# The first projection of a two-block model: twelve of its units, instead of six, begin with the lower half of X

## The diff under test

`W_IN_HALVED` goes from 6 to 12. The twelve units can't keep a bank each, so they alternate between banks 0 and 1: after a unit's lower half ScalarE copies the partial sum to its place in `proj` (SBUF), and after its upper half, which starts a new sum in PSUM, VectorE adds the bank to `proj`. VectorE, not ScalarE, also copies the nine units that aren't halved. Groups 2 and 3 of `w_ada` are spread over 48 slots instead of 24, and the tables of the later groups, of attention and of the recurrence are moved to later slots.

```diff
-W_IN_HALVED, W_IN_BANK = 6, (2, 3, 4, 5, 0, 1)
+W_IN_HALVED = 12
...
-        self.ada_at, self.columns_at = {}, {4 * W_IN_HALVED - 9: 2, 4 * W_IN_HALVED - 1: 3}
+        self.ada_at, self.columns_at = {}, {2 * W_IN_HALVED + 2: 2, 4 * W_IN_HALVED - 1: 3}
         for step in range(2 * KT, 4 * KT):
-            self.ada_at.setdefault((step - 2 * KT) * 3 // 4, []).append(step)
+            self.ada_at.setdefault((step - 2 * KT) * 3 // 2, []).append(step)
         step = 4 * KT
-        for slots in (range(26, 104, 4), range(104, 168, 8), range(170, 264, 5), range(264, 330, 3), range(330, 411, 3),
+        for slots in (range(50, 128, 4), range(128, 192, 7), range(192, 290, 5), range(290, 330, 2), range(330, 411, 3),
...
     for half in range(2):
         for c in range(n):
+            if half and c < 2:
+                pe.wait_ge(k["w_in_lower"], n - 1 + c)
+            elif c >= 2:
+                pe.wait_ge(k["w_in_evicted" if half else "w_in_lower"], c - 1)
             for q in range(4):
                 pe.wait_ge(k["operand_made"], 4 * half + q + 1)
                 kt = 8 * half + 2 * q
-                pe_products(k, 4 * (n * half + c) + q, lambda j: k.b(W_IN_BANK[c], S, j * S), lambda i: k.ah[:, i, 0:S],
-                            lambda i: k.al[:, i, 0:S], (kt, kt + 1), lambda j, i: kt == 0 and i == 0 and j == 0,
-                            lambda j, i: kt == 14 and i == 1)
+                pe_products(k, 4 * (n * half + c) + q, lambda j: k.b(c % 2, S, j * S), lambda i: k.ah[:, i, 0:S],
+                            lambda i: k.al[:, i, 0:S], (kt, kt + 1), lambda j, i: q == 0 and i == 0 and j == 0,
+                            lambda j, i: q == 3 and i == 1)
...
-A1_ROPE = (32, 41, 44, 47, 51)
-A1 = 47
-A1_GAP = 10
-HG = (104, 184)
+A1_ROPE = (56, 65, 68, 71, 75)
+A1 = 71
+A1_GAP = 9
+HG = (125, 205)
...
 def act_w_in(k):
...
-        if s >= 4 * n and s % 4 == 3:
+        if s < 4 * n and s % 4 == 3:
+            c = s // 4
             k.act.wait_ge(k["eighth_multiplied"], s + 1)
-            evict(s // 4 - n, W_IN_BANK[s // 4 - n])
+            k.act.e.activation(w_in_tiles(k, c), k.b(c % 2, 512), ACT.Copy).then_inc(k["w_in_lower"], 1)
     for c in range(n, 21):
         act_unit(k, c)
-        evict(c, c % 2)
+
+
+def w_in_tiles(k, c):
+    t0 = 2 * W_IN_ORDER[c]
+    return flat(k.proj[:, t0:t0 + 2, :])
...
 def dve_w_in(k):
+    dve, n = k.dve, W_IN_HALVED
     for s in range(8 * 21):
-        if s == 4 * W_IN_HALVED:
+        if s == 4 * n:
             dve_first_mods(k, 1)
             dve_operand(k, 0, 0, k.rs, k.scale1, k.mod[:, 0:16], S, range(8, KT))
         dve_slot(k, s)
+        c = s // 4 - n if s < 8 * n else s // 8
+        if s >= 4 * n and (s % 4 if s < 8 * n else s % 8) == (3 if s < 8 * n else 7):
+            dve.wait_ge(k["eighth_multiplied"], s + 1)
+            if c < n:
+                dve.wait_ge(k["w_in_lower"], c + 1)
+                m = dve.e.tensor_tensor(w_in_tiles(k, c), w_in_tiles(k, c), k.b(c % 2, 512), ALU.add)
+            else:
+                m = dve.e.tensor_copy(w_in_tiles(k, c), k.b(c % 2, 512))
+            m.then_inc(k["w_in_evicted"], 1)
```

More of the change, by code:

```diff
@@ L961, in scores @@
             pe.wait_ge(k["vv_made"], 3 * h + 3)
-            pe.wait_ge(k["head_roots_made"], h) if h else None
+            pe.wait_ge(k["head_roots_made"], 4 + h) if h else None
         if c == 4:
@@ L1114, in act_w_in @@
 def act_w_in(k):
-    def evict(c, b):
-        t0 = 2 * W_IN_ORDER[c]
-        k.act.e.activation(flat(k.proj[:, t0:t0 + 2, :]), k.b(b, 512), ACT.Copy).then_inc(k["w_in_evicted"], 1)
     n = W_IN_HALVED
@@ L1397, in key_root @@
         act.e.activation(k.rsh[:, :, :], k.rsh[:, :, :], ACT.Sqrt, bias=k.col[:, 0:1],
-                         scale=1.0 / P).then_inc(k["k_root_made"], 1)
+                         scale=1.0 / P).then_inc(k["head_roots_made"], 1)
     def query_root(g):
@@ L2080, in key_recip @@
     def key_recip(p, j):
-        dve.wait_ge(k["k_root_made"], p + 1)
+        dve.wait_ge(k["head_roots_made"], p + 1)
         k.key_recip = dve.step(dve.e.reciprocal(k.rsh[:, j, :], k.rsh[:, j, :]))
@@ L2241, in recip @@
     def recip(h):
-        dve.wait_ge(k["head_roots_made"], h + 1)
+        dve.wait_ge(k["head_roots_made"], 4 + h + 1)
         k.recip3 = dve.step(dve.e.reciprocal(proj[:, 2 * h, 0:S], proj[:, 2 * h, 0:S]))
```

## The program it belongs to

```python
mod = (c @ w_ada[l] + b_ada[l])[:, None, :]          # 2048 x 12288
shift1, scale1, gate1, shift2, scale2, gate2 = jnp.split(mod, N_MOD, axis=-1)

h = rmsnorm(x, g_pre_mix[l]) * (1.0 + scale1) + shift1
proj = h @ w_in[l]                                    # the first projection
q_a, k_a, v_a, q_h, f_h, i_h, g_h, gate_a, gate_h = jnp.split(proj, splits, axis=-1)
# then: windowed attention on q_a, k_a, v_a; a gated recurrence on q_h, f_h, i_h;
# their projections, merged by the two gates; w_out; a feed-forward; and a second block
```

## Where the time went without the edit

| | |
|---|---|
| time, median of 3 runs | 2603.48 us (2603.37 to 2607.73) |
| the profiled execution's own time | 2607.73 us |
| its span | 2606.4 us |
| mean granted clock of TensorE | 0.976 of full speed |
| busy: PE, PEld | 2465.9 us (95%), 2275.5 us (87%) |
| busy: DVE, ACT, POOL | 1748.0 us (67%), 1336.2 us (51%), 236.0 us (9%) |
| moved by DMA | 493.14 MB, mean 189 GB/s |
| the chain that ended last | PE 80%, DVE 10%, ACT 5%, DMA 3% |

### Profiler output for the unedited kernel

One profiled execution on the slowest core, in us unless ns is written; L12 is line 12 of the kernel. 1 busy time (PEld: TensorE's weight loads), 2 busy tenths in 40 slices (PEclk: granted clock), 3 DMA queues, 4 the chain that ended last, 5 costly groups with the idle time before them and its releaser, 6 DMA issues.

```text
span 2606.4 us, 42702 instructions
## 1 busy us (share of the span) xinstructions
PE 2465.9 (95%) x17695; PEld 2275.5 (87%) x17695; DVE 1748.0 (67%) x2801; ACT 1336.2 (51%) x2372; POOL 236.0 (9%) x247
## 2 busy tenths in 40 slices
PE   3779999899998999999999998999999999999999
PEld 2679899899997788888888887988888989989999
DVE  6867666777887776567666667665655565665664
ACT  2335556555444555455544555555565554644454
POOL 0001120210002000000000003111110020121100
PEclk7889999999999999999999998999999999999999
DMA  9966656569996687678656763433334534444462
GB/s 320 384 232 194 194 187 202 187 202 302 295 297 189 177 243 212 193 222 242 190 184 190 194 188 124 157 114 124 116 118 135 173 113 146 146 130 128 136 190 98
DMA packets 506591, 493.14 MB, mean 189 GB/s; under 512 B 15063, under 2 KB 480366, under 8 KB 506126
## 3 DMA queue, kind: packets, MB, share of 16 engines
q1 hardware_dynamic: 506398, 490.42, 60.3%
HBM read 488.28 MB, written 2.10 MB: 188 GB/s over the span
## 4 chain that ended last, share of the span: by engine, by line
PE 80%; DVE 10%; ACT 5%; DMA 3%; issue 2%; POOL 1%; SPq 0%; DVEq 0%; ACTq 0%
PE bank L474 19%; PE bank L457 15%; PE bank L459 14%; PE bank L458 14%; PE bank L476 10%; DVE acc L1627 2%; DVE wl L1597 2%; DMA araw<-in_w_ada_dram 2%; ACT wh L1043 1%; PE bank L880 1%; PE bank L977 1%; PE bank L854 1%; PE bank L650 1%; PE bank L437 1%; DVE t L1970 1%
## 5 line engine op out<-in xcount | busy, mean ns | idle before, releaser
L1597 DVE TENSOR_TENSOR wl<-wraw,wh 128x512 fp32r<-128x512 f32 x1464 | 1039.5, 716 | 784.9 <-ACT wh L1043 781.1
L1043 ACT ACTIVATE wh<-wraw 128x512 fp32r<-128x512 f32 x1464 | 917.9, 630 | 1150.9 <-PE bank L459 758.3
L457 PE MATMUL bank<-ah,wh 128*128 128x256 f32 (+1 forms) x3488 | 1029.7, 295 | 24.6 <-DVE wl L1597 14.4
L459 PE MATMUL bank<-ah,wl 128*128 128x256 f32 (+1 forms) x3488 | 997.6, 286 | 0.0
L458 PE MATMUL bank<-al,wh 128*128 128x256 f32 (+1 forms) x3488 | 994.9, 285 | 0.0
L457 PEld LDWEIGHTS bank<-ah,wh 128*128 128x128 f32 x3488 | 665.4, 191 | 60.6 <-issue 21.8
L458 PEld LDWEIGHTS bank<-al,wh 128*128 128x128 f32 x3488 | 663.8, 190 | 3.5 <-issue 1.2
L459 PEld LDWEIGHTS bank<-ah,wl 128*128 128x128 f32 x3488 | 664.1, 190 | 0.0
L474 PE MATMUL bank<-pair,wh 128*128 128x512 f32 x1408 | 495.3, 396 | 8.4 <-DVE pair L1702 4.9
L476 PE MATMUL bank<-pair,wl 128*128 128x256 f32 x1408 | 395.8, 281 | 0.0
L474 PEld LDWEIGHTS bank<-pair,wh 128*128 128x128 f32 x1408 | 265.6, 189 | 70.4 <-DVE pair L1702 9.1
(11 more groups left out here) (349 smaller groups left out, 2198.4 us busy)
## 6 DMA issues: line engine op xcount, KB each, us to landing
araw<-in_w_ada_dram SPq DMA_DIRECT2D x192, 512.0 KB, 5.1
wraw<-in_w_ffn_in_dram SPq DMA_DIRECT2D x176, 512.0 KB, 5.3
wraw<-in_w_in_dram SPq DMA_DIRECT2D x74, 1024.0 KB, 6.2
wraw<-in_attn_w_in_dram SPq DMA_DIRECT2D x48, 1024.0 KB, 5.2
wraw<-in_gla_w_in_dram SPq DMA_DIRECT2D x48, 1024.0 KB, 5.4
wraw<-in_w_ffn_out_dram SPq DMA_DIRECT2D x40, 1024.0 KB, 5.4
wraw<-in_w_out_dram SPq DMA_DIRECT2D x16, 1024.0 KB, 7.2
wraw<-in_attn_w_out_dram SPq DMA_DIRECT2D x16, 1024.0 KB, 5.4
```

What stands on the lines that cost most here:

```text
L457: pe.e.matmul(out(j), wh, ah(kt), start=first(j, i), stop=False, skip_group_check=True)
L459: m = pe.e.matmul(out(j), wl, ah(kt), start=False, stop=last(j, i), skip_group_check=True)
L1043: act.e.activation(k.wh[:, s % RING, :], src, ACT.Copy).then_inc(k["high_made"], 1)
L1597: dve.e.tensor_tensor(k.wl[:, r, :], src, k.wh[:, r, :].bitcast(F32), ALU.subtract).then_inc(k["low_made"], 1)
```

## Measured

Run time stayed within half a per cent, down by 0.3%.

The changed kernel takes 2596.14 us (median of 20 runs, 2591.22 to 2602.34) and the kernel before 2604.37 us (20 runs): 8.2 us, ratio 0.997, 95% interval 0.9964 to 0.9976. It is faster, but by 8.2 of the 20 us forecast, and its time lies above the forecast's range, which ends at 2594 us. The profiled executions differ by more, 2593.8 against 2606.4 us of span, since the profiled one of before took 3 us more than its median and that of the changed kernel 1 us less.

What follows compares the result with a forecast made beforehand. The prediction took the DMA queues and VectorE to hold TensorE in the opening. Moving 34.3 us of work there, less about 14 us of delay, nets 20 us: 2584 us, range 2573 to 2594.

Steps and rivals of the forecast that it cites:

- the 20 us forecast: Whole kernel: net gain, 34.3 us of later work moved into idle time less about 14 us of delay; chance of faster 0.92.
- The opening: From the first product (76 us) to the upper half: 48 slots instead of 24, upper half starting near 158.5 us.
- the queues' extra five megabytes: Before the last w_ada piece: about five more 1024 KB weight pieces (5.2 MB) go out, 13.6 us at 385 GB/s.
- these 14 us: Opening: delay of the upper half, from queues (13.6 us) and from VectorE's splits (14.4 us less the waits filled).
- The half clock: Opening: a shorter spell at the half clock could give 2 us more.
- Attention, recurrence and the remaining pieces move to later slots with the same work: After the opening: these stages keep the same work at later slots; only 1 to 3 us, for denser w_ada pieces, may be lost.
- The terms counted as nothing or small: ScalarE's twelve evictions and VectorE's adds, beside products with bank and buffer slack: nothing; denser w_ada pieces: 1 to 3 us.
- The 1 to 3 us feared: Later w_ada pieces at every second slot: queues must move 0.52 MB in 1.43 us, near what they gave.
- The one way named for time to be lost later: Denser w_ada pieces and the shifted recurrence starve TensorE by more than the 20 us: 2612 us; chance of slower 0.04.

## Review

### Why the prediction missed: the opening gave its 20 us, and two moved numbers took most of it back

**The opening: right.** The forecast said that 24 more slots (34.3 us) would fill TensorE's idle time, that the queues' extra five megabytes would put off the upper half by about 14 us, and that 20 us would remain. The upper half began at 160.71 instead of 145.26 us, and the first product 0.6 us later than before, so the stage took 14.8 us more: 34.3 - 14.8 = 19.5 us. By 161 us TensorE had done 178 matmuls more than before, some 21 us at 168 in 20 us. (The forecast put the old start of the upper half near 144.5 us, 0.8 us too early.) Queues and VectorE were each said to cost these 14 us; which of them set the 14.8 the runs don't separate, as VectorE was busy for 64.67 of the 69 us from 76 us on and its last sum still waited 1.28 us for its transfer. TensorE was busy for 68.31 of the same 69 us, before for 46.95. The half clock came too, but less: the mean granted clock from 76 to 161 us was 0.92 instead of 0.84.

**"Attention, recurrence and the remaining pieces move to later slots with the same work": this step failed.** It counted no loss for the shift, and the main cause of the missing time is that the shift changed the order of instructions in two places: with both put right by one number each the kernel took 2581.35 instead of 2596.14 us. Same work at later slots isn't the same order. The diff also brought the gap between attention's head groups from ten slots to nine, and this put ScalarE's exponentials of the next group, which wait for VectorE, ahead of its copy of the turned weights, which TensorE's scores wait for. TensorE stood for 3.9 and 1.6 us, and its granted clock, which fell to the half level in the first wait, was 0.53 and 0.78 on average in the two stretches of 5 us from 240 us on. With the copy moved ahead by one slot and nothing else, both waits vanished and the kernel took 2589.88 instead of 2596.14 us. With the gap of nine put into the kernel before, and nothing else, the waits appeared there (5.9 us) and it took 2612.50 instead of 2604.42 us. This order on ScalarE is the larger of the two losses: 6.3 against 3.8 us when each is put right alone, and 8.7 against 7.8 us in the traces' own stretches.

**The second loss was a coincidence in the table of w_ada pieces.** A sum of VectorE fell on the very slot at which VectorE makes the second recurrence's key (one `tensor_scalar` of 128 x 1024, which TensorE needs), and stood ahead of it, and both ran beside GpSimd: 2.96 us instead of 1.28 for the sum, 2.45 instead of 0.69 for the key. TensorE waited 7.28 us there, 3.05 us before the change. With these pieces taken one slot later the wait was 2.64 us and the kernel took 2592.37 instead of 2596.14 us; on top of the copy moved ahead, the same step brought 8.5 us more (2589.88 to 2581.35 us). The Trainium skill, page "SBUF — State Buffer", section "Who interferes with whom", says that VectorE's instructions with two inputs in SBUF contend with a GpSimd instruction that reads SBUF, that `tensor_scalar` can do so in its two-port modes, and that whichever issues first has the shared ports for its whole instruction while the other is blocked. The traces agree with it in part. For it: the sum (two SBUF inputs) began at 476.03 us, 0.42 us after GpSimd's subtraction, and took 2.96 us, and the first recurrence's key step, before the change, began as long after GpSimd's and took 2.42 us. Against it: with the pieces one slot later the second recurrence's key step began at 477.81 us, 0.42 us after GpSimd's start at 477.39 us, and took its 0.69 us, and a `wl` step (VectorE's low part of a weight, from two SBUF inputs), begun at 478.41 us, took its 0.69 us as well. So the order of the starts in the profile doesn't decide, and what does is left open here; that the sum ahead and the slower key step made the longer wait doesn't hang on it.

**The two together.** With both numbers moved the kernel took 2581.35 us, 23.1 us under the kernel before: the 20 us were there to be had. Of the 3 us above the forecast some lie in the recurrences, where TensorE's waits came to 11.8 us instead of the 14.2 us before the change; where the rest comes from stays open.

**The terms counted as nothing or small.** ScalarE's partial sums and VectorE's adds and copies cost TensorE no wait that the traces show: with the adds and copies in place and ScalarE's copy of the turned weights moved ahead, TensorE's only wait in attention was the 2.0 us that it also had before the change. The 1 to 3 us feared where w_ada pieces come at every second slot did not come: from 640 to 680 us, within these slots, the queues of the changed kernel moved 362 GB/s at a share of 1.04, and TensorE was busy for 40.00 of 40 us.

```profile
640.00:680.00 40.00, 40.00 (x340) 40.00 (x339) 33.61 (x42) 18.42 (x30) 0.00 (x0) 1.00 1.04 362
```

**The range.** It was drawn around the opening's arithmetic with 10 us on either side. The one way named for time to be lost later was the density of pieces and the shifted recurrence in general; the gap between head groups, a constant of the diff, was not priced, and nor was the order of steps that share a slot.

### What to carry to other kernels

In a kernel whose engines take their side work from tables of slots, a moved constant can reorder the instructions of an engine, and one that waits then holds up those behind it, as ScalarE's exponential held up its copy here. For every constant in a diff, write down which steps now share a slot or change places, and ask whether the one now ahead waits for another engine. When a stage gives what was forecast and the total doesn't, list the waits of the bottleneck engine before and after, and try each new one by a single number; here two such numbers were worth 14.8 us, more than the 8.2 us that the change itself had left.

### What the runs showed of the hardware that was not expected

The waits of TensorE cost more here than their length. The two for the copy of the turned weights, 5.5 us together, went with 43.1 us for the sixteen slots around them, which took 34.4 us with the copy moved ahead: 8.7 us. The granted clock was at its half level, 1.2 GHz, for part of the 10 us from 240 us on (means 0.53 and 0.78); by these means, as an estimate, 5 x 0.47 + 5 x 0.22 = 3.4 us of full speed were lost to it, a part of them within the wait. In the second recurrence it was alike: with the wait of 7.28 us, which ended at 481.41 us, the mean clock from 480 to 490 us was 0.69, and 1.00 with the wait cut to 2.64 us.

And one VectorE instruction varied beside GpSimd: the same 128 x 1024 `tensor_scalar` took 0.69 us in some places and 2.42 to 2.45 us in others, the same sum 1.28 or 2.96 us, and an earlier start of GpSimd in the profile stood beside both the short and the long times of the `tensor_scalar`.
